# Weight stores, first casts and TensorE drains in a hybrid convolution and linear attention layer

## The diff under test

Three things are changed. First, `store_tile`: the GR units 40 to 47 are stored in the first tile, and of the other 56 late units every third is stored in the first, 13 in the second and 24 in the third. The number of fresh units is then 88, 37 and 24 in tiles 1 to 3 (before: 88, 38 and 26). Second, before the first tile the order of `pre_sq`, `pre_mul` and `pre_pe` is interleaved, and units 0 to 4 are cast there, all on VectorE, ahead of the casts of `wglr`, `taps` and `m32`; each cast queues the loads that its buffer lets go. Third, the four drains of each tile are left out (two in `gate_in`, two around the convolution).

```diff
         def store_tile(uid):
-            i = uid - 32
-            if i < 0 or i % 5 in (0, 2):
+            if uid < 24 or 40 <= uid < 48:
                 return 0
-            return 1 if i % 5 == 4 else 2
+            n = uid - 32 if uid < 40 else uid - 40
+            return 0 if n % 3 == 0 else 1 if n % 9 in (1, 4) else 2
...
-        def cast_one(m):
+        def cast_one(m, eng=None):
             i, slot = staged.pop(m), m % NB
+            if eng is None:
+                eng = "dve" if m % 2 == 0 else "act"
...
-            elif m % 2 == 0:
+            elif eng == "dve":
...
+        def early_cast():
+            cast_one(pos["cast"], "dve")
+            pos["cast"] += 1
+            while load_one(pos["load"], 0):
+                pos["load"] += 1
...
         def gate_in(t):
             hbuf = t % 2
             bi = next_pbank()
-            S.op("pe", lambda e: e.drain())
             for kc in range(8):
...
-            S.op("pe", lambda e: e.drain())
             S.op("act", lambda e, bi=bi: e.activation(out=glr[:], in_=pb[bi][:], func=AF.Copy),
...
-            S.op("pe", lambda e: e.drain())
             for c in range(8):
                 conv_mm(t, c)
-            S.op("pe", lambda e: e.drain())
             handoff(U4ALL, OVER)
...
         while load_one(pos["load"], 0):
             pos["load"] += 1
-        for s_ in range(4):
-            pre_sq(0, s_)
-        for s_ in range(4):
-            pre_mul(0, s_)
-            pre_pe(0, s_)
+        pre_sq(0, 0)
+        pre_sq(0, 1)
+        pre_mul(0, 0)
+        pre_mul(0, 1)
+        pre_pe(0, 0)
+        pre_sq(0, 2)
+        pre_mul(0, 2)
+        early_cast()
+        pre_pe(0, 1)
+        pre_sq(0, 3)
+        pre_mul(0, 3)
+        for _ in range(4):
+            early_cast()
+        pre_pe(0, 2)
+        pre_pe(0, 3)
```

## The computation

```python
h = rms_norm(x, norm_g)
proj = h @ w_in
c_val, c_gate, c_z, q, k, v, g_lr, g_r, m_conv, m_gla = split(proj)
# convolution branch
u = c_val * sigmoid(c_gate)
u = depthwise_causal_conv(u, conv_w, width=31) + conv_b
y_conv = (silu(layer_norm(u)) * silu(c_z)) @ w_conv_out
# gated linear attention, 4 heads, chunk-parallel
log_a = log_sigmoid(g_lr @ gate_w2 + gate_b) / 16
o = rms_norm(gla_chunked(q, k, v, log_a))
y_gla = (o * silu(g_r)) @ w_gla_out
# merge, output projection, residual, norm
y = sigmoid(m_conv) * y_conv + sigmoid(m_gla) * y_gla
out = rms_norm(x + y @ w_out, final_g)
```

## Baseline

| stretch of the slowest core, us | TensorE busy us | granted clock | DMA share | GB/s |
|---|---|---|---|---|
| 0 to 32 | 9.76 | 1.00 | 0.68 | 201 |
| 32 to 110 | 51.27 | 0.80 | 1.03 | 287 |
| 110 to 230 | 109.69 | 0.96 | 0.90 | 281 |
| 230 to 420 | 177.82 | 0.97 | 0.84 | 258 |
| 420 to 610 | 184.56 | 0.99 | 0.83 | 250 |
| 610 to 800 | 189.01 | 1.00 | 0.86 | 244 |
| 800 to 990 | 188.15 | 1.00 | 0.75 | 201 |
| 990 to 1180 | 188.80 | 1.00 | 0.78 | 206 |

### One profiled run, no edit

One profiled execution on the slowest core, in us unless ns is written; L12 is line 12 of the kernel. 1 busy time (PEld: TensorE's weight loads), 2 busy tenths in 40 slices (PEclk: granted clock), 3 DMA queues, 4 the chain that ended last, 5 costly groups with the idle time before them and its releaser, 6 DMA issues.

```text
span 1533.7 us, 27762 instructions; the slowest of 8 cores (1520.6 to 1533.7 us)
## 1 busy us (share of the span) xinstructions
PE 1442.3 (94%) x8592; PEld 684.7 (45%) x8592; DVE 888.6 (58%) x1264; ACT 633.9 (41%) x1079; POOL 559.7 (36%) x664
## 2 busy tenths in 40 slices
PE   4668998999999999999999999999999999999997
PEld 2223443444544455444544444444544445444543
DVE  2258645676546765478536674376635675376633
ACT  5224844337643365423523353332534254232621
POOL 2116212434224432346224442254424352352523
PEclk9879999999999999999999999999999999999999
DMA  6997998986879779797796959697795958778561
GB/s 209 295 273 236 288 331 293 250 244 213 289 240 257 217 227 316 252 269 226 202 251 187 225 155 257 179 216 203 182 279 188 216 166 225 208 204 218 162 192 56
DMA packets 214639, 348.82 MB, mean 227 GB/s; under 512 B 67424, under 2 KB 100448, under 8 KB 214496
## 3 DMA queue, kind: packets, MB, share of 16 engines
q1 hardware_dynamic: 214352, 346.92, 79.4%
q0 software_dynamic: 144, 0.13, 0.1%
HBM read 259.81 MB, written 39.85 MB: 195 GB/s over the span
## 4 chain that ended last, share of the span: by engine, by line
PE 75%; DVE 6%; DMA 6%; SPq 5%; issue 3%; ACT 2%; POOL 1%; DVEq 0%; POOLq 0%; ACTq 0%
PE ps_pb L423 35%; PE ps_pb L433 13%; PE ps_pb L679 12%; PE ps_pb L834 7%; DMA sb_stg<-w 4%; PE ps_pb L541 4%; SPq L532 3%; DVE sb_U L547 2%; DVE sb_FP L554 1%; DMA sb_wn<-w_b 1%; SPq L378 1%; PE ps_pb L742 1%; PE ps_pb L751 1%; PE ps_pb L746 1%; DMA sb_U<-x 1%
## 5 line engine op out<-in xcount | busy, mean ns | idle before, releaser
L423 PE MATMUL ps_pb<-sb_hT,sb_wn 128*128 128x512 bf16 x2168 | 494.4, 383 | 14.7 <-DVE sb_wn L366 6.9
L423 PEld LDWEIGHTS ps_pb<-sb_hT,sb_wn 128*128 128x128 bf16 x2168 | 212.2, 99 | 268.3 <-issue 29.7
L423 PE MATMUL ps_pb<-sb_hT,sb_stg 128*128 128x512 bf16 x904 | 203.4, 379 | 1.0 <-ACT sb_yb L550 1.0
L679 PE MATMUL ps_pb<-sb_wn,sb_hT 128*128 128x512 bf16 x768 | 180.5, 392 | 23.9 <-ACT sb_wn L369 19.4
L433 PE MATMUL ps_pb<-sb_big,sb_wn 128*128 128x512 bf16 x728 | 168.9, 381 | 0.0
L978 POOL TENSOR_TENSOR sb_yb<-sb_FP 128x512 bf16<-128x512 f32 x64 | 81.1, 1267 | 181.0 <-DVE sb_FP L975 181.0
L423 PEld LDWEIGHTS ps_pb<-sb_hT,sb_stg 128*128 128x128 bf16 x904 | 87.9, 98 | 103.4 <-issue 2.4
L679 PEld LDWEIGHTS ps_pb<-sb_wn,sb_hT 128*128 128x128 bf16 x768 | 76.4, 100 | 123.9 <-issue 40.4
L556 POOL TENSOR_TENSOR sb_FP<-sb_FP,sb_yb 128x512 f32<-128x512 f32 x56 | 73.1, 1305 | 145.6 <-ACT sb_yb L550 145.6
L708 POOL TENSOR_SCALAR sb_Rbf<-sb_Tst,sb_gar 128x256 bf16<-128x256 f32 x128 | 66.7, 538 | 162.4 <-DVE sb_Tst L757 162.4
L589 POOL TENSOR_TENSOR sb_U<-sb_U,sb_FP 128x512 f32<-128x512 f32 x64 | 97.4, 1551 | 56.2 <-DVE sb_FP L575 56.2
(11 more groups left out here) (118 smaller groups left out, 2028.5 us busy)
## 6 DMA issues: line engine op xcount, KB each, us to landing
sb_wn<-w_b SPq DMA_DIRECT2D x354, 256.0 KB, 4.5
sb_stg<-w SPq DMA_DIRECT2D x152, 512.0 KB, 7.9
sb_stg<-w_b SPq DMA_DIRECT2D x198, 256.0 KB, 4.0
sb_big<-sb_u SPq DMA_DIRECT2D x256, 135.0 KB, 7.0
w_b<-sb_wn SPq DMA_DIRECT2D x88, 256.0 KB, 7.9
sb_U<-x SPq DMA_DIRECT2D x36, 512.0 KB, 7.1
out<-sb_U SPq DMA_DIRECT2D x32, 512.0 KB, 5.3
sb_xa<-x SPq DMA_DIRECT2D x28, 512.0 KB, 6.0
```

The costliest lines, as they stand in the source:

```text
L423: S.op("pe", lambda e, bi=bi, kc=kc, wap=wap: e.matmul(pb[bi][:], lhsT=wap[:, kc * 128:(kc + 1) * 128], rhs=hT[:, hbuf, kc, :], start=(kc ...
L679: S.op("pe", lambda e, bi=bi, kc=kc, s=s, wap=wap: e.matmul(pb[bi][:], lhsT=hT[:, hbuf, kc, s * 128:(s + 1) * 128], rhs=wap[:, (kc % 2) * ...
```

## A guess before measuring

The prediction took TensorE to wait for weights in the first tile and to be about 99% busy in tiles 4 to 8. 6 + 3 + 5 = 14 us off 1537 gave 1523 us, with 1509 to 1535 holding it 8 times in 10.

## Timing with the edit

The edit saved 1.6% of the run time.

The changed kernel takes 1513.95 us (median of four runs, 1512.2 to 1515.09) against 1536.51 us before: the ratio is 0.9842 with a 95% interval of 0.9816 to 0.9868, 22.6 us less. Executions in which the cores of one die or of both ran at a lower granted clock (1543 to 1767 us) count in no comparison, which leaves a single execution of the kernel with the casts in their old place and two or three of the other experiments, so these are read mainly by their traces.

The account below looks back on a forecast made before the run.

Parts of the forecast that it names:

- All three mechanisms: Earlier loads in the first tile, bf16 units for the second wide projection, no waits beside drains: 6, 3 and 5 us off.
- the first casts: First token tile: casting five units on VectorE as they land starts the next loads 6 to 8 us sooner; 6 us off.
- the stores: Second wide projection, tiles 2 and 3: reading bf16 takes 5 us off, less 2 for denser fp32 units elsewhere.
- the missing drains: Waits beside the drains, about 1.0 us a tile, 8 us in eight tiles if all went; 5 us taken off.
- the 2 us given back: Late units outside the second wide projection: denser fp32 units (37 of 56, not 38 of 64, in the second tile) cost 2 us.
- the later start of the gate: First tile: VectorE casts unit 4 before the gate's weights, so the gate starts about 2 us later.
- the refill of the array in another tile shape: At the drains: a part of the 8 us of waits is this refill and stays, so 5 us were taken.

## Afterwards

### Why the prediction was right in sign and too small

The prediction took 14 us off, to 1523 us; measured are 22.6 us, to 1513.95, inside the stated range of 1509 to 1535. All three mechanisms were there; two of the three sizes were too small. The gain is made at three places, read as means of the eight cores: the first casts bring the first convolution 9.1 us forward, the stores take 7.5 us out of the silu gate's wide projections of tiles 2 and 3, and the missing drains save 5.2 us from the third convolution to the end. Together that is 21.8 us; the mean of the cores fell by 20.9 us, the slowest core by 21.7 (1533.7 to 1512.0). The prediction had 6, 3 and 5 us.

At the end of the kernel these sizes are less certain. Putting one part back costs 7.4 us (first casts), 3.5 us (drains) and 6.2 us (stores, on six cores) there, but single cores lie between -6 and 17 us, with a scatter that arises in the first two tiles, so each is good to two or three us. The timed runs with one part put back, 1521.6, 1519.5 and 1526.2 us as medians, have intervals that overlap. So the split rests on the places, not on the ends.

**The stores were the term that was mis-sized.** The prediction took 5 us off for the silu gate's four-unit groups in tiles 2 and 3 and gave 2 us back for denser fp32 units elsewhere, 3 us in all. Measured at the place itself are 3.6 and 3.9 us, 7.5 us; the same two numbers came out with those eight units alone moved to the first tile, and with the old choice of stores put back the gain at these two places was gone. Two steps failed.

First, the term counted the idle time only (2.6 and 3.0 us for casts; the two projections took 2.8 and 3.1 us longer than in the changed kernel on the cores that lost nothing else). On half of the cores, in each of the two tiles, TensorE's clock fell to the lower of its two levels after that pause. The kernel before, TensorE's timeline on core 7 and then on core 0:

```profile
346.22 1.46 PE L679 MATMUL ps_pb<-sb_wn,sb_hT 128*128 128x512 bf16 x6
...
350.30 14.37 PE L679 MATMUL ps_pb<-sb_wn,sb_hT 128*128 128x512 bf16 x58 [2.62 <-ACT sb_wn L369]
```

```profile
339.09 1.46 PE L679 MATMUL ps_pb<-sb_wn,sb_hT 128*128 128x512 bf16 x6
...
343.17 12.68 PE L679 MATMUL ps_pb<-sb_wn,sb_hT 128*128 128x512 bf16 x58 [2.62 <-ACT sb_wn L369]
```

The wait is the same 2.62 us, but behind it the same 58 matmuls take 14.37 us on core 7 and 12.68 on core 0. The granted clock in these stretches, three of core 7 and then one of core 0 (last three numbers: granted clock, DMA share, GB/s):

```profile
346.00:350.00 4.00, 1.68 (x8) 0.59 (x6) 4.00 (x6) 2.89 (x3) 4.00 (x6) 1.00 0.17 71
350.00:355.00 5.00, 4.70 (x14) 1.83 (x15) 5.00 (x5) 3.70 (x6) 5.00 (x4) 0.66 0.51 157
355.00:365.00 10.00, 10.00 (x54) 4.81 (x53) 3.81 (x6) 7.91 (x13) 0.85 (x1) 1.00 0.67 238
```

```profile
343.00:348.00 5.00, 4.83 (x23) 2.26 (x24) 5.00 (x5) 3.57 (x6) 5.00 (x4) 1.00 0.49 157
```

A mean of 0.66 right behind the pause is a part of the time at 1.2 GHz and the rest at 2.4; core 0 stayed at 1.00. The drop cost 14.37 - 12.68 = 1.7 us. The Trainium skill's page "TensorE: Matmul & The Clock Gate", section "What's actually happening", tells of these two levels, the lower one being granted after the engine has been idle; this trace agrees, with 0.66 as a mean of both, and it shows that the same wait costs the drop on one core and not on another. Without the wait the 64 matmuls took 13.6 us from first start to last start on every core; before they took 16.4 to 18.4. That the busy time of a group contained a clock loss stood in the profile before: 395 ns for a matmul where the undisturbed ones show 379.

Second, no run shows the 2 us given back. Between the first and the second convolution the changed kernel does lose 2.7 us of what it is ahead, but the six other kernels lose 0.8 to 2.5 us there, the one with the old stores 0.8 and the one with the eight units alone 1.6, while single cores differ by more than 10 us. And with the eight units alone moved, the mean gain at the end was 22.4 us, against 20.9 with the denser units elsewhere: the rest of the new choice shows neither a gain nor a loss.

**The first casts were sized low, with the right mechanism.** Forecast were 6 us; at the first convolution they give 9.1 us and at the end 7.4. What cost was a queue: the five staging buffers were full, the cast of unit 1 (ScalarE's first, which the prediction counted as its second) stood behind the gate's exponentials on ScalarE, and the queue that issues all weight loads waited 10.9 us for that one buffer. The queue's line in the kernel before, core 7, 0 to 110 us (us in total, times, longest):

```profile
SPq L139 <- ACT sb_wn L369: 10.9, 1, 10.9
```

The prediction had the next loads start 6 to 8 us sooner; on this core the seventh to the tenth were queued 8.8 to 10.9 us sooner (the seventh at 21.28 us instead of 32.13). With the casts in their old order but units 1 and 3 on VectorE, 6.9 of the 9.1 us at the first convolution came back; with the casts early but two of them on ScalarE, the first convolution was 10.6 us ahead of the kernel before (11.0 in the changed kernel), though the gate started 2 us later still. So the later start of the gate, which the prediction rightly foresaw (1.3 us instead of its 2), lies on no path that lasts: the first tile is held by the loads. From 32 to 110 us the DMA engines are busy all the time, at 300 GB/s (287 before). The Trainium skill's page "HBM Reference", section "Specifications (TRN2)", gives a core about 358 GB/s when both cores of a memory stack stream; no stretch listed here reaches that.

**The drains came out at the size forecast, but not as it was reckoned.** Forecast were 5 of the 8 us in the waits beside them, the rest being left for the refill of the array in another tile shape. Without the drains the kernel gains 4.3 us from the fourth convolution to the eighth, about 1.1 us a tile, and with the drains alone put back nothing; from the third convolution to the fourth it gains 1.0 us more than with them. That is as much a tile as the waits showed, so in these tiles nothing had to be left for a refill: 5.2 us from the third convolution to the end. That the first two tiles, where TensorE waits for weights anyway, gave the other part is not shown: at the second convolution the kernel with drains was 2.1 us ahead, with cores between 12 us ahead and 6 behind. The forecast total was met in part by luck, since it took a share of eight tiles where six give the whole of theirs.

What stays open lies between the first and the second convolution: where 2.7 us of the gain go, what the drains cost there, and whether the new choice of stores gives something back. No run here was made to tell the waits for loads from the waits for other engines in that stretch.

### What to carry to other kernels

Operands that are used in a group should come in the cheapest form and from the shortest path: here the fourth unit was needed after 1.46 us of matmuls and its cast was late, while the units used one by one in the same two tiles waited for no cast on the core shown. When one queue issues all loads in order, look for the one buffer whose release stands behind long work on another engine; it stops every load behind it, and any engine that is free will do to release it. Size a wait on TensorE by the whole stage against an undisturbed one, not by its idle time, since the matmuls behind the pause may run at half the clock, as they did here on half of the cores.

### What the runs showed of the hardware

- A drain on TensorE between matmuls of 32 columns and of full width cost 0.40 us behind the gate (0.95 against 0.55 us from the gate's first matmul to the next of full width), though the instruction itself is not in the busy time; its gaps appear as waits for "issue" of 0.2 to 0.3 us.
- With a drain at the change of shape the next matmul started 0.59 us (into the convolution) to 0.71 us (out of it, and out of the gate) after the last one, without a drain 0.31 us at all four places of a tile, as medians of the eight cores from the fourth tile on. These steps add up to 1.5 us a tile, of which 1.0 to 1.1 us reached the time of a tile.
- The same pause of 2.62 us at the same place cost 1.7 us more on one core than on another, by the granted clock alone (0.66 and 1.00 in the 5 us behind it).
